# Top-k threshold by bisection: the same eighteen counting passes with another update between them

## The chip, the cores and the metric

The kernel runs on the 8 cores of one Trainium2 chip. Each core runs the same program on its own share of the query rows. The metric is the device time, in microseconds, of the slowest core.

## The reference, cut to what matters

One layer of a hybrid decoder trunk: input projection, causal pooling, sparse attention, cross attention, gated merge, and a mixture of experts. The change touches one step of the sparse attention, the choice of the 256 keys for each query.

```
dots  = einsum('bqhd,bsd->bqhs', qi_b, ki)
score = einsum('bqhs,bqh->bqs', relu(dots), wi_b)      # 4 index heads
score = where(key_pos <= t, score, -inf)
_, idx = top_k(score, 256)
logits = einsum(q_b, k[idx]) * scale;  p = softmax(logits);  out = einsum(p, v[idx])
```

## The kernel before, in words

**The stages.** The first stage (0 to about 1546 us of the span) projects all 8192 tokens to keys and values, and the core's own tokens to queries. The second, called stage C below (1546 to about 3088 us), is the sparse attention. The rest does cross attention, pooling, the gated merge and the experts. The stages are parted by barriers: every engine waits there for every other.

**Stage C.** A core owns 8 blocks of 128 queries, s = 0 to 7. Block s attends to L = 1024 (s + 1) keys. The kernel gathers nothing. It finds, for each query, a threshold that 256 scores reach, turns "below the threshold" into an additive mask, and runs dense attention under this mask. Three functions do it:

- `c_indexer(s)`: for each group of 512 keys, four matmuls (tile psI), four relus on ScalarE (rh) and four VectorE operations that add them up into the score tile sm, 128 queries by L in fp32.
- `c_threshold(s)`: VectorE takes the maximum (hi0) and minimum (m1, m2) of the row, and bisects between them, NITER = 18 times. One iteration has four VectorE instructions: `mid` (the middle), a pass over all L scores that counts those at or above mid (output cjunk, count in cnt), `gew` (the width if the count is at least 256, else 0), and `lo` (the lower bound moves up by gew times a power of two). The count appears in the trace as two instructions, the pass (TENSOR_SCALAR_CACHE_REDUCE) and a read of its accumulator (DVE_READ_ACCUMULATOR). Then, for each 1024 keys, VectorE writes the mask (mb), TensorE transposes it (psM) and ScalarE copies it (maskT).
- `c_attention(s)`: for each of 6 heads and each group of 512 keys, mask and logits on TensorE (psL), the exponential on ScalarE (pT), and the product with the values on TensorE (psO). At the end of each head ScalarE copies the result (osb). Keys and values come by transfers on SP's queue.

**The order.** Each engine runs its instructions in the order in which they were recorded: indexer(0), threshold(0), and then for each s: indexer(s+1), attention(s), threshold(s+1), finalize(s). So VectorE computes threshold(s+1) while TensorE and ScalarE run attention(s). The mask transposes of s+1 stand behind attention(s) in TensorE's queue, and indexer(s+2) stands behind them.

**The waits.** The class `Kern` records each instruction with the buffers that it reads (R) and writes (W), and `_record` and `emit` turn these into semaphore waits, among instructions of the same engine too. A wait is put in only where a semaphore value is needed that this engine has not already waited for. The padding instructions that `_record` knows of are off (`pad_ap` is None).

All instructions are issued from the line L153, so the rows are told apart by tile names. GpSimd (POOL) has nothing to do in stage C before the change.

Of the kernel before, what the change touches and what calls it, by code (L numbers as in the profile page):

```python
# [10 lines left out]
ALU = mybir.AluOpType  # L11
# [12 lines left out]
NITER = 18  # L24
# [140 lines left out]
def build(NS):  # L165
# [6 lines left out]
    K = Kern(nc, es)  # L172
# [41 lines left out]
    def sb(st, name, shape, dt=F32):  # L214
        t = st.enter_context(nc.sbuf_tensor("s_" + name, list(shape), dt))
        return t, Buf(name)
# [105 lines left out]
    for c0 in range(0, 1536, 512):  # L322
        K.dma("pool", BWA, R=[Bw], W=[BWA]).dma_start(
            out=WA[:, :, c0:c0 + 512], in_=w_in[:, C_K + c0:C_K + c0 + 512].rearrange("(k p) c -> p k c", p=128))
    K.dma("pool", BWA, R=[Bw], W=[BWA]).dma_start(
        out=WA[:, :, 1536:1600], in_=w_in[:, C_KI:C_KI + 64].rearrange("(k p) c -> p k c", p=128))
# [153 lines left out]
    stC = ExitStack()  # L480
# [4 lines left out]
    cjunk, Bcjunk = sb(stC, "cjunk", [128, LMAX], U8)  # L485
# [11 lines left out]
    lo, Blo = sb(stC, "lo", [128, 1])  # L497
    w0, Bw0 = sb(stC, "w0", [128, 1])
    mid, Bmid = sb(stC, "mid", [128, 1])
    gew, Bgew = sb(stC, "gew", [128, 1])  # L500
    cnt, Bcnt = sb(stC, "cnt", [128, 32])
    osb2 = [sb(stC, "osb%d" % i, [128, 6, VW]) for i in range(2)]
    rden, Brden = sb(stC, "rden", [128, 6])
    attn_b, Battn_b = sb(stC, "attn_b", [128, 6, 128], BF16)
# [6 lines left out]

    K.dma("sp", Btmask, W=[Btmask]).dma_start(out=tmask[:], in_=tailmask_d[:, :])
    cstate = {"rh": 0, "pt": 0, "kv": 0}

    def c_indexer(s):
        L = 1024 * (s + 1)
        NG = L // 512
        tcol = slice(s * 128, (s + 1) * 128)
        sm, Bsm = sm2[s % 2]
        for g in range(NG):  # L520
            for h in range(4):
                pI, BpI = psI[(g * 4 + h) % 2]
                K.pe(R=[BqiT, BkiT], W=[BpI]).matmul(pI[:, :], lhsT=qiT[:, h, tcol], rhs=kiT[:, g * 512:(g + 1) * 512], start=True, stop=True)
                r_t, Br_t = rh[cstate["rh"] % 4]
                cstate["rh"] += 1
                K.act(R=[BpI], W=[Br_t]).activation(out=r_t[:], in_=pI[:, :], func=AF.Relu)
                dst = sm[:, g * 512:(g + 1) * 512]
                if h == 0:
                    if g >= NG - 2:
                        tg = g - (NG - 2)  # L530
                        K.dve(R=[Br_t, Bsgn, Btmask], W=[Bsm]).scalar_tensor_tensor(
                            out=dst, in0=r_t[:], scalar=sgn[:, s, 0:1], in1=tmask[:, tg * 512:(tg + 1) * 512], op0=ALU.mult, op1=ALU.add)
                    else:
                        K.dve(R=[Br_t, Bsgn], W=[Bsm]).tensor_scalar(dst, r_t[:], sgn[:, s, 0:1], None, op0=ALU.mult)
                else:
                    K.dve(R=[Br_t, Bsgn, Bsm], W=[Bsm]).scalar_tensor_tensor(
                        out=dst, in0=r_t[:], scalar=sgn[:, s, h:h + 1], in1=dst, op0=ALU.mult, op1=ALU.add)

    def c_threshold(s):
        L = 1024 * (s + 1)  # L540
        sm, Bsm = sm2[s % 2]
        maskT, BmaskT = maskT2[s % 2]
        K.dve(R=[Bsm], W=[Bhi0]).tensor_reduce(out=hi0[:], in_=sm[:, 0:L], axis=AX.X, op=ALU.max)
        K.dve(R=[Bsm, Btmask], W=[Bttmp]).scalar_tensor_tensor(
            out=ttmp[:], in0=tmask[:], scalar=-2.0, in1=sm[:, L - 1024:L], op0=ALU.mult, op1=ALU.add)
        K.dve(R=[Bttmp], W=[Bm1]).tensor_reduce(out=m1[:], in_=ttmp[:], axis=AX.X, op=ALU.min)
        if L > 1024:
            K.dve(R=[Bsm], W=[Bm2]).tensor_reduce(out=m2[:], in_=sm[:, 0:L - 1024], axis=AX.X, op=ALU.min)
            K.dve(R=[Bm1, Bm2], W=[Blo]).tensor_tensor(out=lo[:], in0=m1[:], in1=m2[:], op=ALU.min)
        else:  # L550
            K.dve(R=[Bm1], W=[Blo]).tensor_copy(lo[:], m1[:])
        K.dve(R=[Bhi0, Blo], W=[Bw0]).tensor_tensor(out=w0[:], in0=hi0[:], in1=lo[:], op=ALU.subtract)
        K.dve(R=[Bw0], W=[Bw0]).tensor_scalar(w0[:], w0[:], 1.001, 1e-6, op0=ALU.mult, op1=ALU.add)
        K.dve(W=[Bcnt]).memset(cnt[:], 0.0)
        for it in range(NITER):
            sc = 2.0 ** -(it + 1)
            K.dve(R=[Bw0, Blo], W=[Bmid]).tensor_scalar(mid[:], w0[:], sc, lo[:, 0:1], op0=ALU.mult, op1=ALU.add)
            K.dve(R=[Bsm, Bmid, Bcnt], W=[Bcjunk, Bcnt]).tensor_scalar(
                cjunk[:, 0:L], sm[:, 0:L], mid[:, 0:1], None, op0=ALU.is_ge, op1=ALU.add, accum_out=cnt[:, it:it + 1])
            K.dve(R=[Bcnt, Bw0], W=[Bgew]).scalar_tensor_tensor(  # L560
                out=gew[:], in0=cnt[:, it:it + 1], scalar=255.5, in1=w0[:], op0=ALU.is_ge, op1=ALU.mult)
            K.dve(R=[Bgew, Blo], W=[Blo]).scalar_tensor_tensor(
                out=lo[:], in0=gew[:], scalar=sc, in1=lo[:], op0=ALU.mult, op1=ALU.add)
        for pc in range(L // 1024):
            m_t, Bm_t = mb[pc % 2]
            K.dve(R=[Bsm, Blo], W=[Bm_t]).tensor_scalar(
                m_t[:], sm[:, pc * 1024:(pc + 1) * 1024], lo[:, 0:1], -30000.0, op0=ALU.is_lt, op1=ALU.mult)
            for c in range(8):
                K.pe(R=[Bm_t, Bidb], W=[BpsM]).transpose(psM[:, c * 128:(c + 1) * 128], m_t[:, c * 128:(c + 1) * 128], identb[:])
            K.act(R=[BpsM], W=[BmaskT]).copy(maskT[:, pc * 8:(pc + 1) * 8, :].rearrange("p c t -> p (c t)"), psM[:, :])  # L570
# [49 lines left out]

    c_indexer(0)
    c_threshold(0)
    for s in range(NS):
        if s + 1 < NS:
            c_indexer(s + 1)
        c_attention(s)
        if s + 1 < NS:
            c_threshold(s + 1)
        c_finalize(s)
# [47 lines left out]
    for c0 in range(0, 1024, 512):  # L677
        K.dma("pool", BWkv, R=[Bw], W=[BWkv]).dma_start(
            out=Wkv[:, :, c0:c0 + 512], in_=wmkv_d[:, c0:c0 + 512].rearrange("(k p) c -> p k c", p=128))
    K.dma("pool", BWxq, R=[Bw], W=[BWxq]).dma_start(  # L680
        out=Wxq[:], in_=w_in[:, C_XQ:C_XQ + 512].rearrange("(k p) c -> p k c", p=128))
    K.pool(W=[Bvm]).memset(vm[:], 1.0)
    for mtile in range(2):
# [5 lines left out]
            out=mbf[:], in0=m_t[:], scalar=rs[:, 0:1], in1=gmem[:], op0=ALU.mult, op1=ALU.mult)  # L689
# [33 lines left out]
    for i in range(NS):  # L723
        tcol = slice(i * 128, (i + 1) * 128)
        for h in range(4):
# [12 lines left out]
            out=cross_b[:], in0=xo[:, :, 0:128], in1=xrd[:].unsqueeze(2).to_broadcast([128, 4, 128]), op=ALU.mult)  # L738
# [16 lines left out]
    for c0 in (0, 512):  # L755
        w = min(512, 768 - c0)
        K.dma("pool", BWup, R=[Bw], W=[BWup]).dma_start(
            out=Wup[:, :, c0:c0 + w], in_=w_in[:, C_UP + c0:C_UP + c0 + w].rearrange("(k p) c -> p k c", p=128))
# [7 lines left out]
    for cc in range(8):  # L766
# [13 lines left out]
        d = 1  # L780
        wi_ = 0
        while d < (2 << g):
# [7 lines left out]
            out=fin[:, :, 16:144], in0=cur[:, :, 16:144], in1=invcnt[:, g, :].rearrange("p (s t) -> p s t", t=128), op=ALU.mult)  # L790
        K.dve(R=[Bfin, Bu_t], W=[BpTt]).tensor_tensor(
            out=pTt[:, cc, :].rearrange("p (s t) -> p s t", t=128), in0=fin[:, :, 16:144], in1=u_t[:, :, 16:144], op=ALU.subtract)
# [41 lines left out]
    for j in range(KC):  # L834
# [4 lines left out]
        for (o, w) in NTC:  # L839
            for br in range(3):  # L840
                pg_, Bpg_ = psGa[br]
                for kc in range(KC):
# [3 lines left out]
                    out=sg[br][0][:, 0:w], in_=pg_[:, 0:w], func=AF.Sigmoid, bias=bgT[:, br * 16 + j:br * 16 + j + 1], scale=1.0)  # L846
# [51 lines left out]
    for cg in range(4):  # L898
        W_t, BW_t = Wo_[cg % 2]
        K.dma("pool", BW_t, R=[Bw], W=[BW_t]).dma_start(  # L900
            out=W_t[:], in_=wo_d[:, cg * 512:(cg + 1) * 512].rearrange("(k p) c -> p k c", p=128))
# [11 lines left out]
    for i in range(NS):  # L913
# [3 lines left out]
            out=x2n[:], in0=x2, scalar=o_rs[:, 0:1], in1=gffn[:], op0=ALU.mult, op1=ALU.mult)  # L917
# [16 lines left out]
    def bc(ap, shape):  # L934
        return ap.to_broadcast(shape)
# [9 lines left out]
        out=R_("prod")[:], in0=lgE, in1=bc(R_("ohg")[:].unsqueeze(3), [128, NS, 4, 4]), op=ALU.mult)  # L945
    K.dve(R=[B_("prod")], W=[B_("les")]).tensor_reduce(
        out=R_("les")[:], in_=R_("prod")[:].rearrange("p s g j -> p s j g"), axis=AX.X, op=ALU.add)
# [3 lines left out]
        out=R_("le2")[:], in0=R_("oh1")[:], scalar=-1.0e30, in1=R_("les")[:], op0=ALU.mult, op1=ALU.add)  # L951
# [12 lines left out]
        out=comb[:].rearrange("p s (g j) -> p s g j", g=4), in0=bc(R_("cl2")[:].unsqueeze(2), [128, NS, 4, 4]),  # L964
        in1=bc(R_("ohg")[:].unsqueeze(3), [128, NS, 4, 4]), op=ALU.mult)
# [13 lines left out]
    for e in range(NE):  # L979
        Wd_t, BWd_t = Wd[e % 2]  # L980
        a_t, Ba_t = actT[e % 2]
        for fc in range(4):
# [3 lines left out]
                out=Wgu_t[:, :, 0, :], in_=weg_d[e, :, fc * 128:(fc + 1) * 128].rearrange("(k p) c -> p k c", p=128))  # L986
            K.dma("pool", BWgu_t, R=[Bw], W=[BWgu_t]).dma_start(
                out=Wgu_t[:, :, 1, :], in_=weu_d[e, :, fc * 128:(fc + 1) * 128].rearrange("(k p) c -> p k c", p=128))
            if fc == 0:
                K.dma("pool", BWd_t, R=[Bw], W=[BWd_t]).dma_start(  # L990
                    out=Wd_t[:], in_=wed_d[e, :, :].rearrange("(k p) c -> p k c", p=128))
# [12 lines left out]
        for i in range(NS):  # L1004
            for cg in range(4):
                pD, BpD = psD[cg]
                for fc in range(4):
# [4 lines left out]
                    out=dst, in0=pD[:, :], scalar=comb[:, i, e:e + 1], in1=dst, op0=ALU.mult, op1=ALU.add)  # L1012
# [83 lines left out]
```

How the kernel before makes its waits and increments, by code:

```python
                def body(e, ops=ops, ename=ename):  # L135
                    seen = {}
                    for toks, name, a, kw, tok in ops:
                        need = {}
                        for t in toks:
                            if t[0] == "c":
                                key, val = ("c", t[1]), rank[t[1]][t[2]]
                            else:
                                key, val = ("d", t[1]), t[2]
                            if seen.get(key, 0) >= val:
                                continue
                            need[key] = max(need.get(key, 0), val)
                        for key, val in need.items():
                            seen[key] = val
                            sem = self.csem[key[1]] if key[0] == "c" else self.dsem[key[1]][0]
                            e.wait_ge(sem, val)
                        if name is None:
                            continue
                        ins = getattr(e, name)(*a, **kw)
                        if DEBUG_NAMES is not None:
                            DEBUG_NAMES[ins.ins.name] = (ename, name, {k: str(v) for k, v in kw.items() if k.startswith("op") or k == "func"})
                        if tok[0] == "c":
                            if tok[2] in rank[ename]:
                                ins.then_inc(self.csem[ename], 1)
                        else:
                            ins.then_inc(self.dsem[tok[1]][0], 16)
```

## Time and profile before

| | us |
|---|---|
| two runs shown | 5687.05 and 5930.36 (median 5808.71) |
| the profiled execution, its own time | 5690.49 |
| its span, slowest core | 5688.9 (cores: 5659.7 to 5688.9) |
| VectorE busy | 2770.7 |
| the counting passes, 144 in all | 721.8 |

The span runs from the first to the last instruction of the core. Matmuls and weight loads overlap, so busy shares do not add to one. "Idle before" tells how long an engine stood still ahead of an instruction and what released it.

### The profile page before, as it was taken

To read this page: it belongs to the slowest core of one execution; us is meant where nothing else is said; L and a number is where in the kernel's file an instruction comes from. 1 tells how busy PE (TensorE), PEld (TensorE's weight loads), DVE (VectorE), ACT (ScalarE), POOL (GpSimd) and SP (SyncE) were. 2 spreads that over 40 slices of the span, in tenths; PEclk is the share of its full clock that TensorE was granted. 3 is DMA by queue.
4 is the path that set the end of the run, shared out by engine and by line. 5 is a ranking of instruction groups with operands and counts; after the bars stand their busy time and mean duration, and the time that the engine had idled before them with its cause. 6 is when DMAs were issued, how large, how long until landed. Compare 5 with 4: busy or idle time off the path is not lost.

```text
span 5688.9 us, 63537 instructions; the slowest of 8 cores (5659.7 to 5688.9 us)
## 1 busy us (share of the span) xinstructions
PE 4024.3 (71%) x20808; PEld 2040.2 (36%) x20808; DVE 2770.7 (49%) x3241; ACT 1410.2 (25%) x2334; POOL 979.2 (17%) x1220
## 2 busy tenths in 40 slices
PE   3777777773324556556554447997857999999997
PEld 2443434432212233232332223443353444444443
DVE  2666666664688889898800112221122333324323
ACT  2545454442323323424222121111020000000000
POOL 2454444443400000000000001221001111111110
PEclk9888888886655555555555768998958999999998
DMA  5222222224101223232335225876507765765671
GB/s 109 71 75 75 82 75 82 75 70 100 49 24 56 61 78 93 60 100 70 91 116 147 32 36 52 75 72 110 116 1 90 89 76 62 86 78 66 80 84 65
DMA packets 572962, 430.45 MB, mean 76 GB/s; under 512 B 437120, under 2 KB 493312, under 8 KB 561024
## 3 DMA queue, kind: packets, MB, share of 16 engines
q0 software_dynamic: 439056, 163.38, 25.3%
q1 hardware_dynamic: 133584, 263.00, 15.2%
q8 instruction: 175, 2.87, 0.2%
q14 instruction: 147, 1.20, 0.1%
HBM read 545.26 MB, written 44.43 MB: 104 GB/s over the span
## 4 chain that ended last, share of the span: by engine, by line
PE 49%; DVE 26%; ACT 9%; issue 7%; DMA 6%; POOL 1%; DVEq 1%; ACTq 0%; POOLq 0%; SPq 0%
PE p_psGU L153 15%; DVE s_cjunk L153 10%; PE p_psD L153 7%; PE p_psGa L153 6%; DVE s_ang L153 5%; PE p_psA L153 5%; PE p_psL L153 3%; PE p_psBr L153 2%; DMA s_WA<-w_in 2%; PE p_psW L153 2%; ACT s_pT L153 2%; PE p_psO L153 2%; ACT s_xb L153 2%; DVE s_sm L153 1%; ACT s_rh L153 1%
## 5 line engine op out<-in xcount | busy, mean ns | idle before, releaser
L153 PE MATMUL p_psA<-s_WA,s_xT 128*128 128x512 bf16 (+3 forms) x4480 | 845.0, 350 | 127.5 <-DMA s_WA<-w_in 119.8
L153 PE MATMUL p_psGU<-s_h2T,s_Wgu 128*128 128x512 bf16 x4096 | 891.2, 380 | 31.9 <-DMA s_Wgu<-w_e_up 31.9
L153 DVE TENSOR_SCALAR_CACHE_REDUCE s_cjunk<-s_sm,s_mid 128x1024 uint8<-128x1024 f32 (+7 forms) x144 | 721.8, 5012 | 18.6 <-DVE s_mid L153 1.0
L153 PEld LDWEIGHTS p_psA<-s_WA,s_xT 128*128 128x128 bf16 x4480 | 383.9, 101 | 575.7 <-issue 228.7
L153 PEld LDWEIGHTS p_psGU<-s_h2T,s_Wgu 128*128 128x128 bf16 x4096 | 401.7, 98 | 518.5 <-issue 38.3
L153 PE MATMUL p_psO<-s_Vp,s_pT 128*128 128x132 bf16 x1728 | 258.5, 305 | 411.3 <-ACT s_pT L153 411.3
L153 DVE TENSOR_TENSOR s_actT<-s_sil,p_psGU 128x512 bf16<-128x512 f32 x128 | 88.1, 688 | 821.2 <-PE p_psGU L153 821.2
L153 PE MATMUL p_psD<-s_Wd,s_actT 128*128 128x512 bf16 x2048 | 444.6, 379 | 17.9 <-DVE s_actT L153 17.9
L153 ACT ACTIVATE s_pT<-p_psL 128x512 bf16<-128x512 f32 x432 | 257.9, 597 | 727.9 <-PE p_psL L153 727.7
L153 DVE SCALAR_TENSOR_TENSOR s_acc<-p_psD,s_comb,s_acc 128x512 f32<-128x512 f32 x512 | 384.4, 751 | 82.0 <-PE p_psD L153 28.8
L153 ACT ACTIVATE s_sil<-p_psGU 128x512 f32<-128x512 f32 x128 | 76.4, 597 | 1242.0 <-PE p_psGU L153 1242.0
L153 PE MATMUL p_psT<-s_identb,s_xb 128*128 128x128 bf16 x1168 | 125.9, 292 | 349.3 <-DVE s_xb L153 318.2
L153 PE MATMUL p_psGa<-s_hT,s_Wg 128*128 128x512 bf16 x1536 | 338.4, 380 | 26.5 <-DMA s_Wg<-w_in 26.5
L153 ACT ACT_TABLE_LOAD x152 | 195.0, 1283 | 621.9 <-DVE s_ss L153 511.4
L153 PEld LDWEIGHTS p_psO<-s_Vp,s_pT 128*128 128x128 bf16 x1728 | 152.8, 127 | 514.1 <-issue 514.1
L153 POOL TENSOR_TENSOR s_rtmp<-s_kn,s_cs 128x384 f32<-128x384 f32 x288 | 286.6, 995 | 46.3 <-POOL s_kn L153 15.3
L153 PEld LDWEIGHTS p_psD<-s_Wd,s_actT 128*128 128x128 bf16 x2048 | 199.2, 98 | 263.3 <-issue 25.4
L153 PE MATMUL p_psL<-s_qT,s_KTp 128*128 128x128 bf16 x1728 | 273.0, 312 | 4.7 <-DMA s_KTp<-KT_scr 4.7
L153 POOL DMA_DIRECT2D s_Wkv<-w_mem_kv x2 | 2.4, 1176 | 1587.4 <-DMA aT_scr<-s_aTst 1544.8
L153 PE MATMUL p_psL<-s_maskT,s_identb 128*128 128x512 bf16 x432 | 272.8, 631 | 0.7 <-ACT s_maskT L153 0.7
L153 PEld LDWEIGHTS p_psL<-s_qT,s_KTp 128*128 128x128 bf16 x1728 | 219.9, 148 | 125.1 <-issue 125.1
L153 DVE RECIPROCAL s_rs<-s_sd 128x1 f32<-128x1 f32 x73 | 12.0, 164 | 494.5 <-ACT s_sd L153 494.5
(196 smaller groups left out, 4776.9 us busy)
## 6 DMA issues: line engine op xcount, KB each, us to landing
s_xt<-x_all SPq DMA_DIRECT2D x64, 1024.0 KB, 5.0
s_Vp<-V_scr SPq DMA_DIRECT2D x216, 264.0 KB, 2.8
s_KTp<-KT_scr SPq DMA_DIRECT2D x216, 256.0 KB, 2.8
s_Wgu<-w_e_gate POOLq DMA_DIRECT2D x64, 512.0 KB, 8.5
s_Wgu<-w_e_up POOLq DMA_DIRECT2D x64, 512.0 KB, 6.6
s_Wd<-w_e_down POOLq DMA_DIRECT2D x16, 2048.0 KB, 17.1
s_Wg<-w_in POOLq DMA_DIRECT2D x48, 512.0 KB, 6.8
V_scr<-s_Vst SPq DMA_DIRECT2D x16, 792.0 KB, 8.3
```

The lines of the kernel that those rows point to most:

```text
L153: ins = getattr(e, name)(*a, **kw)
```

## The change

Instead of carrying `lo` and `w0` and computing `mid` from them, the new code keeps the next test point as a difference of two numbers, b - a. Before the loop, GpSimd fills a table pw with the powers 2^-(it+2), once, and VectorE computes from it two tables of 18 widths, wt = pw * w0 and wt2 = 2 * wt, for each block. The lower bound is first moved down a little and the width is made larger to match. In the loop there are three VectorE instructions: the counting pass, which now tests `sm - a >= b`; the new b from the old a, the old b and wt, which does not need the count; and the new a, which is wt2 if the count is at least 256 and else 0. The counting pass becomes a scalar_tensor_tensor: it has sm and the one-column tile b, broadcast over L, as its two tensor inputs, and a as its per-partition scalar. The zeroing of cnt is gone. After the loop one more instruction computes lo.

```diff
+    K.pool(W=[Bzcol]).memset(zcol[:], 0.0)
+    for it in range(NITER):
+        K.pool(W=[Bpw]).memset(pw[:, it:it + 1], float(2.0 ** -(it + 2)))
...
-        K.dve(R=[Bw0], W=[Bw0]).tensor_scalar(w0[:], w0[:], 1.001, 1e-6, op0=ALU.mult, op1=ALU.add)
-        K.dve(W=[Bcnt]).memset(cnt[:], 0.0)
+        K.dve(R=[Bw0], W=[Bgew]).tensor_scalar(gew[:], w0[:], 0.01, 1e-6, op0=ALU.mult, op1=ALU.add)
+        K.dve(R=[Blo, Bgew], W=[Blo]).tensor_tensor(out=lo[:], in0=lo[:], in1=gew[:], op=ALU.subtract)
+        K.dve(R=[Bw0], W=[Bw0]).tensor_scalar(w0[:], w0[:], 1.011, 2e-6, op0=ALU.mult, op1=ALU.add)
+        K.dve(R=[Bpw, Bw0], W=[Bwt]).tensor_scalar(wt[:], pw[:], w0[:, 0:1], None, op0=ALU.mult)
+        K.dve(R=[Bwt], W=[Bwt2]).tensor_scalar(wt2[:], wt[:], 2.0, None, op0=ALU.mult)
+        K.dve(R=[Blo, Bwt2], W=[bb[0][1]]).tensor_tensor(out=bb[0][0][:], in0=lo[:], in1=wt2[:, 0:1], op=ALU.add)
+        a_prev, Ba_prev = zcol, Bzcol
         for it in range(NITER):
-            sc = 2.0 ** -(it + 1)
-            K.dve(R=[Bw0, Blo], W=[Bmid]).tensor_scalar(mid[:], w0[:], sc, lo[:, 0:1], op0=ALU.mult, op1=ALU.add)
-            K.dve(R=[Bsm, Bmid, Bcnt], W=[Bcjunk, Bcnt]).tensor_scalar(
-                cjunk[:, 0:L], sm[:, 0:L], mid[:, 0:1], None, op0=ALU.is_ge, op1=ALU.add, accum_out=cnt[:, it:it + 1])
-            K.dve(R=[Bcnt, Bw0], W=[Bgew]).scalar_tensor_tensor(
-                out=gew[:], in0=cnt[:, it:it + 1], scalar=255.5, in1=w0[:], op0=ALU.is_ge, op1=ALU.mult)
-            K.dve(R=[Bgew, Blo], W=[Blo]).scalar_tensor_tensor(
-                out=lo[:], in0=gew[:], scalar=sc, in1=lo[:], op0=ALU.mult, op1=ALU.add)
+            b_t, Bb_t = bb[it % 2]
+            b_n, Bb_n = bb[(it + 1) % 2]
+            a_n, Ba_n = aa[it % 2]
+            K.dve(R=[Bsm, Ba_prev, Bb_t], W=[Bcjunk, Bcnt]).scalar_tensor_tensor(
+                out=cjunk[:, 0:L], in0=sm[:, 0:L], scalar=a_prev[:, 0:1], in1=b_t[:, 0:1].to_broadcast([128, L]),
+                op0=ALU.subtract, op1=ALU.is_ge, accum_out=cnt[:, it:it + 1])
+            K.dve(R=[Ba_prev, Bb_t, Bwt], W=[Bb_n]).scalar_tensor_tensor(
+                out=b_n[:], in0=a_prev[:], scalar=wt[:, it:it + 1], in1=b_t[:], op0=ALU.subtract, op1=ALU.add)
+            K.dve(R=[Bcnt, Bwt2], W=[Ba_n]).tensor_scalar(a_n[:], cnt[:, it:it + 1], 255.5, wt2[:, it:it + 1], op0=ALU.is_ge, op1=ALU.mult)
+            a_prev, Ba_prev = a_n, Ba_n
+        b_f, Bb_f = bb[NITER % 2]
+        K.dve(R=[Ba_prev, Bb_f, Bwt2], W=[Blo]).scalar_tensor_tensor(
+            out=lo[:], in0=a_prev[:], scalar=wt2[:, NITER - 1:NITER], in1=b_f[:], op0=ALU.subtract, op1=ALU.add)
```

## Rows read from the trace of the kernel before

**Rows 1.** The page: its first line, and the chain that ended last, by line.

```profile
span 5688.9 us, 63537 instructions; the slowest of 8 cores (5659.7 to 5688.9 us)
...
PE p_psGU L153 15%; DVE s_cjunk L153 10%; PE p_psD L153 7%; PE p_psGa L153 6%; DVE s_ang L153 5%; PE p_psA L153 5%; PE p_psL L153 3%; PE p_psBr L153 2%; DMA s_WA<-w_in 2%; PE p_psW L153 2%; ACT s_pT L153 2%; PE p_psO L153 2%; ACT s_xb L153 2%; DVE s_sm L153 1%; ACT s_rh L153 1%
```

**Rows 2.** Windows: stretch, length, busy of PE, PEld, DVE, ACT, POOL, clock, DMA share, GB/s.

```profile
1546.00:2844.00 1298.00, 684.28 (x3631) 373.45 (x3632) 1128.10 (x1121) 412.96 (x708) 0.00 (x0) 0.50 0.24 71
...
3088.00:5689.00 2601.00, 2166.86 (x10120) 1026.81 (x10120) 731.99 (x1006) 259.27 (x444) 282.34 (x263) 0.90 0.57 74
```

**Rows 3.** Waits in 1546 to 2844: us in total, times, longest.

```profile
PE p_psM L153 <- DVE s_mb L153: 191.3, 7, 50.3
```

**Rows 4.** Timeline (start, length, engine), end of attention(5) and threshold(6).

```profile
2555.80 0.27 ACT L153 COPY s_osb<-p_psO 128x132 f32<-128x132 f32 x1 [0.83 <-PE p_psO L153]
2559.30 0.08 DVE L153 DVE_READ_ACCUMULATOR s_cjunk<-s_sm,s_mid 128x1 f32 x1
...
2560.09 1.42 DVE L153 TENSOR_SCALAR s_mb<-s_sm,s_lo 128x1024 bf16<-128x1024 f32 x2 [0.18 <-DVE s_lo L153]
...
2560.99 1.01 PE L153 MATMUL p_psM<-s_identb,s_mb 128*128 128x128 bf16 x8 [5.28 <-DVE s_mb L153]
```

**Rows 5.** The same view, end of threshold(7) and attention(6).

```profile
2824.73 1.42 DVE L153 TENSOR_SCALAR s_mb<-s_sm,s_lo 128x1024 bf16<-128x1024 f32 x2 [0.18 <-DVE s_lo L153]
...
2827.55 1.06 PE L153 MATMUL p_psM<-s_identb,s_mb 128*128 128x128 bf16 x8
```

**Rows 6.** Timeline of VectorE: start of threshold(7) and its first iteration.

```profile
2648.79 0.16 DVE L153 TENSOR_TENSOR s_w<-s_hi,s_lo 128x1 f32<-128x1 f32 x1
2649.06 0.15 DVE L153 TENSOR_SCALAR s_w<-s_w 128x1 f32<-128x1 f32 x1
...
2649.32 0.21 DVE L153 TENSOR_SCALAR s_mid<-s_w,s_lo 128x1 f32<-128x1 f32 x1
2649.66 8.75 DVE L153 TENSOR_SCALAR_CACHE_REDUCE s_cjunk<-s_sm,s_mid 128x8192 uint8<-128x8192 f32 x1
2658.33 0.08 DVE L153 DVE_READ_ACCUMULATOR s_cjunk<-s_sm,s_mid 128x1 f32 x1
2658.53 0.16 DVE L153 SCALAR_TENSOR_TENSOR s_gew<-s_cnt,s_w 128x1 f32<-128x1 f32 x1
2658.79 0.16 DVE L153 SCALAR_TENSOR_TENSOR s_lo<-s_gew,s_lo 128x1 f32<-128x1 f32 x1
2659.06 0.21 DVE L153 TENSOR_SCALAR s_mid<-s_w,s_lo 128x1 f32<-128x1 f32 x1
2659.39 8.75 DVE L153 TENSOR_SCALAR_CACHE_REDUCE s_cjunk<-s_sm,s_mid 128x8192 uint8<-128x8192 f32 x1
```

**Rows 7.** Groups by form, VectorE: names, shapes, count, busy us, mean ns, idle before.

```profile
L153 DVE SCALAR_TENSOR_TENSOR s_sm<-s_rh,s_sgn,s_sm 128x512 f32<-128x512 f32 x216 | 162.3, 751 | 23.7 <-ACT s_rh L153 1.9
L153 DVE TENSOR_SCALAR_CACHE_REDUCE s_cjunk<-s_sm,s_mid 128x8192 uint8<-128x8192 f32 x18 | 157.4, 8746 | 2.2
...
L153 DVE TENSOR_TENSOR s_kn<-s_Ksb,s_fac 128x768 f32<-128x768 f32 x72 | 69.0, 959 | 12.9 <-DVE s_fac L153 12.8
...
L153 DVE TENSOR_SCALAR_CACHE_REDUCE s_cjunk<-s_sm,s_mid 128x1024 uint8<-128x1024 f32 x18 | 23.0, 1279 | 2.6 <-DVE s_mid L153 0.5
...
L153 DVE SCALAR_TENSOR_TENSOR s_ttmp<-s_tmask,s_sm 128x1024 f32<-128x1024 f32 x8 | 9.7, 1215 | 0.0
```

**Rows 8.** Timeline of VectorE, first stage: a short instruction and one behind it.

```profile
1477.28 0.16 DVE L153 SCALAR_TENSOR_TENSOR s_aw<-s_wis,s_sgn 128x4 f32<-128x4 f32 x1 [0.17 <-DVE s_sgn L153]
1477.36 1.17 DVE L153 SCALAR_TENSOR_TENSOR s_ang<-s_invf,s_posO,s_offs 128x192 f32<-128x192 f32 x1
```

**Rows 9.** GpSimd's last instruction ahead of stage C, and threshold(0) on VectorE.

```profile
1543.24 0.61 POOL L153 TENSOR_TENSOR s_kir<-s_itmp,s_aw 128x256 bf16<-128x256 f32 x1 [0.27 <-POOL s_itmp L153]
...
1561.63 0.15 DVE L153 TENSOR_SCALAR s_w<-s_w 128x1 f32<-128x1 f32 x1
```

**Rows 10.** Groups by form, GpSimd: a memset of one column.

```profile
L170 POOL MEMSET const-float32-1.0<- 128x1 f32 x1 | 0.1, 108 | 0.0
```

More of the change, by code:

```diff
@@ L501, in build @@
     cnt, Bcnt = sb(stC, "cnt", [128, 32])
+    pw, Bpw = sb(stC, "pw", [128, NITER])
+    wt, Bwt = sb(stC, "wt", [128, NITER])
+    wt2, Bwt2 = sb(stC, "wt2", [128, NITER])
+    zcol, Bzcol = sb(stC, "zcol", [128, 1])
+    bb = [sb(stC, "bb%d" % i, [128, 1]) for i in range(2)]
+    aa = [sb(stC, "aa%d" % i, [128, 1]) for i in range(2)]
     osb2 = [sb(stC, "osb%d" % i, [128, 6, VW]) for i in range(2)]
```

## The prediction, made before the changed kernel ran

> **What bounds the kernel now.** I read the page's chain of waits first. The counting passes stand in it with 10% of the span, in second place [rows 1], though they are only 721.8 us of VectorE's busy time: about 570 of these 722 us lie on the path. The rest of the chain is other stages, which the change leaves alone. Next, the windows: in the stretch of the thresholds, 1546 to 2844 us, VectorE is busy 1128 of 1298 us, TensorE 684 and ScalarE 413, at a granted clock of 0.50, which is the lower level, 1.2 GHz [rows 2]. VectorE bounds this stretch, but not in every block, and that decides what the change is worth. The view of waits gives the slack: TensorE stood idle for the mask (psM waiting for mb) 7 times, 191.3 us in all [rows 3]. There are 8 thresholds, so seven end later than the work beside them, and one does not. The timeline names it. Threshold(0) has nothing beside it and makes the longest wait, 50.3 us [rows 3]. Attention(s) grows faster with s than threshold(s+1), so the waits shrink block by block down to 5.28 us for threshold(6) [rows 4]. For threshold(7) the first mask is started at 2824.73, but the transposes start at 2827.55 without idle time, behind the last matmuls of attention(6) [rows 5]. There TensorE and ScalarE set the end.
>
> So a shortening of x us per threshold gives 6x from thresholds 0 to 5, at most 5.3 from threshold(6), and nothing from threshold(7).
>
> **One iteration, before.** From the start of one pass to the start of the next it is 2659.39 - 2649.66 = 9.73 us [rows 6]. The accumulator read starts 8.67 us into it; from there gew comes 0.20 later, lo 0.26, mid 0.27, the next pass 0.33. These four steps, 1.06 us, are a serial chain: each instruction waits for the one ahead.
>
> **One iteration, after.** The new chain is read, (b), a, pass.
> - The update of b needs only a and b of the round before, and the pass in front of it has already waited for both, so it carries no new wait. What an instruction without a wait costs I take from a pair of the first stage [rows 8]: the second starts 0.08 us after the start of a 0.16 us instruction, a 0.08 us overlap. So b starts about 0.07 after the read; with its pointer scalar I give it mid's 0.21 us.
> - The update of a waits for the count, which by then is done (gew started 0.20 after the read), and starts behind b, 0.14 later: 0.21 after the read.
> - a has the form of mid (tensor_scalar, one pointer scalar), and the pass waits for it as it did for mid: 0.34.
>
> Sum 0.55 in place of 1.06; I take a saving of 0.50. The unknown is how b and a overlap. At best b is hidden whole under the wait for the count: 0.20 + 0.34, saving 0.53. At worst b costs as much as a waited-for instruction, 0.20 + 0.34 + 0.34, saving 0.19. I take the near-best end since the pair shows just this case [rows 8], an instruction without a wait behind a short one.
>
> The Trainium skill, "VectorE: DVE Perf Modes", sections "The DRAIN you can't avoid" and "Rules for kernel authors", speaks against this: a Vector instruction starts only when the pipe of the last is empty, semaphore or not, and one should reduce the count of operations rather than of waits. By it the gain would be that of one small instruction fewer in each iteration. The pair of the first stage speaks against its strict form [rows 8].
>
> **The pass itself.** It changes from a tensor_scalar with accumulator to a scalar_tensor_tensor with accumulator and two fp32 inputs. The old form costs (8746 - 1279) / 7168 = 1.042 ns for each element, and 212 ns fixed [rows 7]. A scalar_tensor_tensor with two fp32 SBUF inputs takes 1215 ns for 1024 elements, and 751 for 512: again 1.042 a piece (533 + 218) [rows 7]. A broadcast input costs nothing extra either: 959 ns for 768 elements with the factor broadcast [rows 7]. So I cost the new form at 5 ns more, 0.1 us per threshold. No row shows this operation with an accumulator, and that is the large unknown. Its lower bound is zero, since no two-input row is faster than one element in 1.042 ns. For the upper bound I take one more cycle for each element, as if the sum took a turn of its own; it is the first rival. I take the lower end because three rows of two-input operations lie there.
>
> **Around the loop.** Before, from w's subtraction to the first pass, 2649.66 - 2648.79 = 0.87 us. After: subtraction to gew 0.27, to lo 0.27, w without a wait 0.10, to wt 0.26, to wt2 0.34 (a pointer scalar, as mid), to b 0.27, to the pass 0.27, in all 1.78: 0.91 more. Zeroing cnt goes, inside the 0.87. At the end, from the read to mb it was 2560.09 - 2559.30 = 0.79 [rows 4]; now 0.21 + 0.34 + 0.34 = 0.89, 0.10 more. The loop has 17 full iterations between first and last pass.
>
> Saving per threshold: 17 x 0.50 - 0.91 - 0.10 - 0.10 = 7.4 us.
>
> **GpSimd.** 19 one-column memsets at the start of stage C, once. 0.11 us each [rows 10] and at most the 0.27 us wait of a dependent instruction [rows 9] make 7.2 us. GpSimd is free from 1543.9, the barrier falls near 1546, and the first reader of pw comes behind w at 1561.63 [rows 9]: ended by 1554, cover 7 us. Were each to cost 1 us instead, threshold(0) would start some 4 us later. GpSimd's later transfers wait for the end of stage C, far behind. No transfer is added or moved, and SP's queue is untouched. TensorE, once idle for the mask, simply gets it earlier; the transposes, the copies and the next indexer follow as before.
>
> **Sum.** 6 x 7.4 = 44.4, and threshold(6) gives 5.3 of its 7.4, together 50 us. From the profiled execution's 5690.5 us this gives **5641 us**, 0.9% less. The two runs shown lie at 5687 and 5930: the profiled one is at the lower, and their median, 5809, is 2% above it. An execution like the upper one would by the same 50 us be about 5880.
>
> **Rivals.**
>
> 1. *The new pass takes two cycles for each element.* Place: all 144 passes. For it: no row shows a scalar_tensor_tensor with an accumulator, and now two streams are read and a sum kept. Against: without the sum it runs at one [rows 7], and the old form with the sum too. Price: 1.042 x 1024 x 18 = 19.2 us for each 1024 keys, times 36 for the eight blocks = 691. Less 8 x 7.4 saved and some 2.8 of slack at threshold(7) [rows 5], it is +629: 6320 us. It turns slower than before once the pass costs more than 0.09 ns extra per element (58 / 691 of a cycle), and slower by 2% from about 0.26 ns. The Trainium skill, "Vector Engine (DVE) Microarchitecture Reference", section "Points that are easy to get wrong", says this of the operation: with two non-bf16 SBUF sources the throughput halves, both read ports being used and none left for reading back the accumulator. The rows without accumulator contradict it as a general rule; with one, no row here tests it. Chance 0.12.
>
> 2. *The small instructions do not overlap.* With b at a full step, 17 x 0.19 - 1.1 = 2.1 us per threshold, times 7: 15 us, 5676. With just one small step of 0.27 gone per iteration, 17 x 0.27 - 1.0 = 3.6, times 7: 25 us, 5665; this is what the skill's counting rule would give. For it: short instructions that wait all show 0.26 to 0.34. Against: the pair of the first stage [rows 8]. Chance of both 0.20.
>
> 3. *More than 2% faster.* All of the 1.06 us per iteration removed from the seven thresholds would be 7 x 18 x 1.06 = 134 us less the cap, so 114 us can't come from here; it would take a higher granted clock for TensorE in stage C, and nothing there changes its work. Chance 0.04.
>
> 4. *A dearer broadcast or a slower start,* a mixed case above 2%: 0.03.
>
> My forecast has the remaining 0.61.
>
> **How the numbers follow.** About 2% is what a measurement of this kernel can tell from no change. The forecast and rival 2 are both within it: same 0.81. Slower 0.15, faster 0.04. The range: lower end 5622, the best bound (0.53, 53 us) and 0.3% of spread between executions; upper end 5885, which takes in rival 2 (5676) and an execution like the upper of those shown, and leaves out rival 1. The likeliest case's own range is 5622 to 5695.
>
> **What would show it.** The pass at 8192 keys: 8.75 us if the step is right, about 17.3 if rival 1 holds. From the accumulator read to the next pass: 0.55 right, 0.8 to 0.9 for rival 2. Pass to pass at 8192 keys: 9.2. TensorE's wait for the mask: six or seven waits, near 140 us in all, threshold(6)'s close to zero. Threshold(7) would end about 10 us ahead of attention(6), and attention(7) keep its pace. The prediction is wrong if the pass changes its rate, if GpSimd's memsets hold up threshold(0), or if TensorE's clock leaves 0.50 in this stretch.

## The result and the profile after

The changed kernel took 5777.95 us in the median of 12 runs (5632.58 to 5982.41); the kernel before, 5832.67 us in the median of 10 (5686.78 to 6086.48). The ratio of comparable runs is 0.9903, 95% interval 0.9888 to 0.9919: about 1% faster, and clear of noise. In many executions of either kernel the cores of one die, or of both, get a lower granted clock in the stages outside the attention (0.754 against 0.778 over the span in one run of the changed kernel, where they take 5751 to 5801 us and the others 5607 to 5633), and the medians hold such executions while the ratio leaves them out. The profiled execution took 5635.59 us, against 5690.49 before: 54.9 us less, where 50 were forecast.

The page of the changed kernel, its first line and the chain by line, beside [rows 1]:

```profile
span 5634.0 us, 62872 instructions; the slowest of 8 cores (5602.8 to 5634.0 us)
...
PE p_psGU L153 15%; DVE s_cjunk L153 8%; PE p_psD L153 7%; PE p_psGa L153 6%; DVE s_ang L153 6%; PE p_psA L153 4%; PE p_psL L153 4%; ACT s_pT L153 3%; PE p_psO L153 3%; PE p_psBr L153 2%; DMA s_WA<-w_in 2%; DVE s_sm L153 2%; PE p_psW L153 2%; ACT s_xb L153 2%; DMA s_Wkv<-w_mem_kv 1%
```

The passes lost two points of share although each takes as long as before. Threshold(6) has left the path, and attention's rows (psL, pT, psO) have gained a point each: in one block the bound moved from VectorE to attention, on TensorE and ScalarE.

Windows of the changed kernel, stage C and the stages behind it, beside [rows 2] (stretch, length, busy of PE, PEld, DVE, ACT, POOL, clock, DMA share, GB/s):

```profile
1546.40:2794.00 1247.60, 672.70 (x3586) 374.67 (x3643) 1105.96 (x1017) 415.12 (x710) 1.82 (x19) 0.50 0.25 74
3033.00:5634.00 2601.00, 2152.50 (x9939) 1027.40 (x10120) 731.92 (x1007) 259.31 (x444) 282.78 (x263) 0.90 0.57 74
```

The clock is where it was (0.50 and 0.90), and the stages behind stage C, from the first Wkv transfer to the end of the span, take 2600.0 us (5634.0 - 3034.0; before 5688.9 - 3088.6 = 2600.3). The whole gain lies in stage C.

The start of threshold(7) in the changed kernel, on VectorE's timeline, beside [rows 6]:

```profile
2594.34 0.16 DVE L153 TENSOR_TENSOR s_w<-s_hi,s_lo 128x1 f32<-128x1 f32 x1
2594.60 0.15 DVE L153 TENSOR_SCALAR s_gew<-s_w 128x1 f32<-128x1 f32 x1
2594.86 0.16 DVE L153 TENSOR_TENSOR s_lo<-s_lo,s_gew 128x1 f32<-128x1 f32 x1
2594.94 0.15 DVE L153 TENSOR_SCALAR s_w<-s_w 128x1 f32<-128x1 f32 x1
2595.19 0.24 DVE L153 TENSOR_SCALAR s_wt<-s_pw,s_w 128x18 f32<-128x18 f32 x1
2595.53 0.18 DVE L153 TENSOR_SCALAR s_wt<-s_wt 128x18 f32<-128x18 f32 x1
2595.82 0.16 DVE L153 TENSOR_TENSOR s_bb<-s_lo,s_wt 128x1 f32<-128x1 f32 x1
2596.08 8.75 DVE L153 SCALAR_TENSOR_TENSOR s_cjunk<-s_sm,s_zcol,s_bb 128x8192 uint8<-128x8192 f32 x1
```

From w's subtraction to the first pass: 1.74 us (0.87 before; 1.78 forecast). Each step that waits costs 0.25 to 0.34, and the one that doesn't (the second s_w, which had nothing new to wait for) 0.08. The pass takes 8.75 us.

The last iteration of threshold(7), its end, and TensorE and ScalarE beside it, in the changed kernel:

```profile
2752.20 8.75 DVE L153 SCALAR_TENSOR_TENSOR s_cjunk<-s_sm,s_aa,s_bb 128x8192 uint8<-128x8192 f32 x1
2760.87 0.08 DVE L153 DVE_READ_ACCUMULATOR s_cjunk<-s_sm,s_aa,s_bb 128x1 f32 x1
2760.87 0.21 DVE L153 SCALAR_TENSOR_TENSOR s_bb<-s_aa,s_wt,s_bb 128x1 f32<-128x1 f32 x1
2761.06 0.21 DVE L153 TENSOR_SCALAR s_aa<-s_cnt,s_wt 128x1 f32<-128x1 f32 x1
2761.38 0.22 DVE L153 SCALAR_TENSOR_TENSOR s_lo<-s_aa,s_wt,s_bb 128x1 f32<-128x1 f32 x1
2761.78 1.42 DVE L153 TENSOR_SCALAR s_mb<-s_sm,s_lo 128x1024 bf16<-128x1024 f32 x2 [0.18 <-PE p_psL L153]
...
2773.11 1.06 PE L153 MATMUL p_psM<-s_identb,s_mb 128*128 128x128 bf16 x8
2773.40 0.27 ACT L153 COPY s_osb<-p_psO 128x132 f32<-128x132 f32 x1 [0.84 <-PE p_psO L153]
```

The update of b has the start time of the accumulator read; a follows 0.19 after the read, which is where gew stood before; the reader of a follows 0.32 later. From the read to that reader 0.51, where it was 1.06. And VectorE starts the first mask 11.3 us before TensorE can use it (2773.11 - 2761.78), where it was 2.8 us [rows 5]. This is the part of the gain that is lost.

TensorE's wait for the mask in the changed kernel, beside [rows 3] (us in total, times, longest):

```profile
PE p_psM L153 <- DVE s_mb L153: 136.0, 6, 41.5
```

Six waits, one fewer, and 191.3 - 136.0 = 55.3 us less: the gain of the kernel, read from one line. Of these, 5.28 are threshold(6)'s whole wait [rows 4], and the other six lost 50.0, 8.3 us each in the mean. Block by block, from TensorE's timeline, the waits of thresholds 0 to 6 were 50.3, 41.0, 34.8, 27.0, 20.4, 12.5 and 5.3 us, and those of thresholds 0 to 5 are now 41.5, 33.0, 26.5, 18.8, 12.1 and 4.0: 8.0 to 8.8 less in each.

### The profile page after: what moved, and what is told of

Its sections match the earlier page's. It is cut to its first block, busy times and chain, and to the rows that moved or that the text cites. A ratio compares the mean times of both kernels' runs of the same rounds, so it can differ in the third digit from the quotient of the medians.

```text
span 5634.0 us, 62872 instructions; the slowest of 8 cores (5602.8 to 5634.0 us)
## 1 busy us (share of the span) xinstructions
PE 3971.1 (70%) x20451; PEld 2040.9 (36%) x20808; DVE 2749.2 (49%) x3137; ACT 1410.8 (25%) x2334; POOL 982.9 (17%) x1239
## 4 chain that ended last, share of the span: by engine, by line
PE 50%; DVE 24%; ACT 10%; issue 8%; DMA 6%; POOL 1%; DVEq 0%; ACTq 0%; POOLq 0%; SPq 0%
PE p_psGU L153 15%; DVE s_cjunk L153 8%; PE p_psD L153 7%; PE p_psGa L153 6%; DVE s_ang L153 6%; PE p_psA L153 4%; PE p_psL L153 4%; ACT s_pT L153 3%; PE p_psO L153 3%; PE p_psBr L153 2%; DMA s_WA<-w_in 2%; DVE s_sm L153 2%; PE p_psW L153 2%; ACT s_xb L153 2%; DMA s_Wkv<-w_mem_kv 1%
## 5 line engine op out<-in xcount | busy, mean ns | idle before, releaser
L153 PE MATMUL p_psA<-s_WA,s_xT 128*128 128x512 bf16 (+3 forms) x4376 | 819.5, 346 | 145.2 <-DMA s_WA<-w_in 119.0
L153 DVE SCALAR_TENSOR_TENSOR s_cjunk<-s_sm,s_aa,s_bb 128x1024 uint8<-128x1024 f32 (+7 forms) x136 | 682.3, 5017 | 15.2 <-DVE s_aa L153 1.4
L153 POOL TENSOR_TENSOR s_rtmp<-s_kn,s_cs 128x384 f32<-128x384 f32 x288 | 287.1, 997 | 46.3 <-POOL s_kn L153 15.3
L153 PEld LDWEIGHTS p_psT<-s_identb,s_xb 128*128 128x128 bf16 x1168 | 110.0, 135 | 373.7 <-issue 373.1
```

The costliest lines, as they stand in the source:

```text
L153: ins = getattr(e, name)(*a, **kw)
```

## The experiments

Spans are of the slowest core. The runs are compared by stage C, from the issue of the tmask transfer to the issue of the first Wkv transfer, which closes the stage; its granted clock is 0.50 on every core in every run. Before the change this stretch is 1542.5 us, after it 1487.5, on the slowest core. Over the eight cores of one execution it lies between 1541.9 and 1543.1 before and between 1487.2 and 1489.0 after, so differences of one or two us between runs say nothing. The two ends in the changed kernel, and in the kernel before (tile rows: duration in ns, then first and last start):

```profile
L153 SPq DMA_DIRECT2D s_tmask<-tailmask x1: 334/334/334, 1546.5 to 1546.5; - x1
L153 POOL DMA_DIRECT2D s_Wkv<-w_mem_kv x2: 1142/1179/1216, 3034.0 to 3078.3; - x2
```

```profile
L153 SPq DMA_DIRECT2D s_tmask<-tailmask x1: 334/334/334, 1546.1 to 1546.1; - x1
L153 POOL DMA_DIRECT2D s_Wkv<-w_mem_kv x2: 1140/1176/1213, 3088.6 to 3132.5; - x2
```

**The update of b is made to wait.**

```diff
-            K.dve(R=[Ba_prev, Bb_t, Bwt], W=[Bb_n]).scalar_tensor_tensor(
+            K.dve(R=[Ba_prev, Bb_t, Bwt, Bcnt], W=[Bb_n]).scalar_tensor_tensor(
```

> The changed kernel with one dependency more: the update of b is made to wait for the count, which it does not need. The number of instructions and their forms stay. Theory A (the gain comes from the missing wait: b runs in the 0.19 us in which a waits for the count): from the accumulator read to the next pass 0.19 + 0.19 + 0.32 = 0.70 us in place of 0.51, so 18 x 0.19 = 3.4 us per threshold; six thresholds lie on the path and threshold(6) has 3.2 us to spare, in all 21 us: span about 5655 us against 5634. Theory B (only the number of instructions counts, waits cost nothing): 0.51 us as before, span 5634.

Measured: span 5650.6 us, stage C 1501.5, 14.0 more than in the changed kernel (12.3 to 15.0 core by core); waits for the mask 149.5 in place of 136.0. Its VectorE timeline in threshold(0), one iteration:

```profile
1569.46 1.28 DVE L153 SCALAR_TENSOR_TENSOR s_cjunk<-s_sm,s_aa,s_bb 128x1024 uint8<-128x1024 f32 x1
1570.68 0.08 DVE L153 DVE_READ_ACCUMULATOR s_cjunk<-s_sm,s_aa,s_bb 128x1 f32 x1
1570.86 0.22 DVE L153 SCALAR_TENSOR_TENSOR s_bb<-s_aa,s_wt,s_bb 128x1 f32<-128x1 f32 x1
1571.00 0.20 DVE L153 TENSOR_SCALAR s_aa<-s_cnt,s_wt 128x1 f32<-128x1 f32 x1
1571.31 1.28 DVE L153 SCALAR_TENSOR_TENSOR s_cjunk<-s_sm,s_aa,s_bb 128x1024 uint8<-128x1024 f32 x1
```

With the same instructions, 0.63 us from the read to the next pass in place of 0.51: theory B falls. Theory A is right in direction and its size was off, 14 us for 21: I had charged the update of a with a second 0.19, but b has now done the waiting for both, and a starts 0.14 after b.

**No update of b at all.** The loop's b keeps its first value, and the bound computed behind the loop uses it too.

```diff
-            b_t, Bb_t = bb[it % 2]
+            b_t, Bb_t = bb[0]
...
-            K.dve(R=[Ba_prev, Bb_t, Bwt], W=[Bb_n]).scalar_tensor_tensor(
-                out=b_n[:], in0=a_prev[:], scalar=wt[:, it:it + 1], in1=b_t[:], op0=ALU.subtract, op1=ALU.add)
```

> The changed kernel without the update of b in the loop (b keeps its first value, so the thresholds are not those of the reference). Theory A (b is hidden under the wait of a for the count): from the accumulator read to the next pass still 0.19 + 0.32 = 0.51 us, span 5634 within a few us. Theory B (each instruction costs its own step of 0.14 to 0.27 us, wait or not): 0.24 to 0.37 us, so 2.5 to 4.9 us less per threshold and 15 to 29 us less in all, span 5605 to 5619.

Measured: span 5637.0, stage C 1487.5, waits 135.7. Threshold(0) on VectorE:

```profile
1569.46 0.08 DVE L153 DVE_READ_ACCUMULATOR s_cjunk<-s_sm,s_aa,s_bb 128x1 f32 x1
1569.65 0.21 DVE L153 TENSOR_SCALAR s_aa<-s_cnt,s_wt 128x1 f32<-128x1 f32 x1
1569.97 1.29 DVE L153 SCALAR_TENSOR_TENSOR s_cjunk<-s_sm,s_aa,s_bb 128x1024 uint8<-128x1024 f32 x1
```

a starts 0.19 after the read with or without b in front of it. The update of b costs nothing: it fills the time in which a waits for the count.

**a first, then b.** The two calls change places.

> The changed kernel with the two updates in the other order: a, then b. Same instructions, same data dependencies. Theory A (what counts is what lies behind the count's wait): read to a 0.19, a to b 0.13 without a wait, b to the pass 0.32, in all 0.64 in place of 0.51 us; 18 x 0.13 = 2.3 us per threshold, six on the path, 14 us: span about 5648. Theory B (count of instructions and chain depth alone): 0.51 us, span 5634.

Measured: stage C 1502.5, 15.0 more than in the changed kernel (12.7 to 15.0 core by core, 13.9 in the middle); waits 149.8, 13.8 more. The span, 5749.1 us, is no test of the 5648 that was expected: 4246.6 us of it lie outside stage C, against 4146.5 in the changed kernel. In threshold(0):

```profile
1568.01 0.08 DVE L153 DVE_READ_ACCUMULATOR s_cjunk<-s_sm,s_aa,s_bb 128x1 f32 x1
1568.20 0.21 DVE L153 TENSOR_SCALAR s_aa<-s_cnt,s_wt 128x1 f32<-128x1 f32 x1
1568.33 0.21 DVE L153 SCALAR_TENSOR_TENSOR s_bb<-s_aa,s_wt,s_bb 128x1 f32<-128x1 f32 x1
1568.64 1.28 DVE L153 SCALAR_TENSOR_TENSOR s_cjunk<-s_sm,s_aa,s_bb 128x1024 uint8<-128x1024 f32 x1
```

0.13 from a to b, 0.63 in all, as theory A had it (0.64, 14 us). The position of b, ahead of the waiting instruction, is worth as much as freedom from the wait.

**The new form of the pass alone**, in the kernel before.

```diff
-            K.dve(R=[Bsm, Bmid, Bcnt], W=[Bcjunk, Bcnt]).tensor_scalar(
-                cjunk[:, 0:L], sm[:, 0:L], mid[:, 0:1], None, op0=ALU.is_ge, op1=ALU.add, accum_out=cnt[:, it:it + 1])
+            K.dve(R=[Bsm, Bmid, Bcnt, Bzcol], W=[Bcjunk, Bcnt]).scalar_tensor_tensor(
+                out=cjunk[:, 0:L], in0=sm[:, 0:L], scalar=zcol[:, 0:1], in1=mid[:, 0:1].to_broadcast([128, L]),
+                op0=ALU.subtract, op1=ALU.is_ge, accum_out=cnt[:, it:it + 1])
```

> The kernel before with only the counting pass changed to the new form (scalar_tensor_tensor, mid broadcast as second input, a zero column as scalar); mid, gew and lo stay. Theory A (the new form of the pass is neutral): 8.75 us at 8192 keys, 1.28 us at 1024, 5 ns more per pass, read to next pass still 1.06 us; span 5689 within a few us. Theory B (part of the gain comes from the form of the pass or from its release): read to next pass or the pass itself shorter, span lower by over 10 us.

Measured: span 5694.4, stage C 1542.4 against 1542.5, waits 191.0 against 191.3. The pass by form (count, busy us, mean ns):

```profile
L153 DVE SCALAR_TENSOR_TENSOR s_cjunk<-s_sm,s_zcol,s_mid 128x8192 uint8<-128x8192 f32 x18 | 157.5, 8752 | 2.0
L153 DVE SCALAR_TENSOR_TENSOR s_cjunk<-s_sm,s_zcol,s_mid 128x1024 uint8<-128x1024 f32 x18 | 23.1, 1285 | 2.3 <-DVE s_mid L153 0.4
```

6 ns more per pass, (8752 - 1285) / 7168 = 1.042 ns for each element. And one iteration of threshold(0), from the accumulator read to the next pass:

```profile
1569.91 0.08 DVE L153 DVE_READ_ACCUMULATOR s_cjunk<-s_sm,s_zcol,s_mid 128x1 f32 x1
...
1570.96 1.28 DVE L153 SCALAR_TENSOR_TENSOR s_cjunk<-s_sm,s_zcol,s_mid 128x1024 uint8<-128x1024 f32 x1
```

1.05 us, as in the kernel before. The pass is neutral, and all of the gain is in what stands between passes.

**Attention shortened, in the kernel before and in the changed one.** Head 5 attends to the first 1024 keys only. The same edit in both:

```diff
+            Lh = 1024 if h == 5 else L
+            NCH = Lh // 128
-            for p0 in range(0, L, PIECE):
-                pw = min(PIECE, L - p0)
+            for p0 in range(0, Lh, PIECE):
+                pw = min(PIECE, Lh - p0)
```

> The kernel before with head 5 of the attention cut to the first 1024 keys (its output is not the reference's), so that attention(s) is shorter by 2 s groups of 2.4 us each. It lifts the cap that attention sets for thresholds 6 and 7. Theory A (cap): attention(7) is 14 groups or 33.6 us shorter, threshold(7) now ends last and gives back the 2.0 us that it was behind; TensorE waits for the mask in all 8 blocks; span about 5653. Its counterpart is the changed kernel with the same cut; the difference of the two is the test: theory A gives 8 x 8.3 = 66 us. Theory B (no cap; the change gives the same 55 us wherever attention ends): difference 55 us.

> The changed kernel with the same cut of head 5 (its output is not the reference's). Theory A (cap lifted, all eight thresholds on the path, 8.3 us each): TensorE waits for the mask in 8 blocks, span 66 us under that of the kernel before with the same cut, about 5587. Theory B (no cap): 55 us under it, about 5598.

Measured: spans 5654.9 and 5586.7, stage C 1506.8 and 1443.6. TensorE's wait for the mask, first in the kernel before with the cut, then in the changed one with the cut:

```profile
PE p_psM L153 <- DVE s_mb L153: 290.5, 8, 50.4
```

```profile
PE p_psM L153 <- DVE s_mb L153: 224.2, 8, 41.5
```

All eight thresholds now end last, and the waits differ by 66.3 us, theory A's 8 x 8.3, against 55.3 without the cut. So attention(5) and attention(6) hid 11 us of what VectorE saved. The spans differ by 68.2 us and the lengths of stage C by 63.2, because the two slowest cores are different ones, 0 and 6. In the second run cores 3 and 6 take 1443.1 and 1443.6 us for stage C and the other six 1440.9 to 1441.5; with core held against the same core, the difference is 64.0 to 67.5 us, 65.5 in the middle. On core 6 the extra time lies in attention(7), 230.1 us from the first transposes to the stage's end; why it is longer there stays open.

**A cheaper lower bound.** At least 256 scores reach the minimum of any 256 of them, so the minimum over the first 256 keys is a valid bound in blocks 1 to 7.

```diff
-        K.dve(R=[Bsm, Btmask], W=[Bttmp]).scalar_tensor_tensor(
...
-        if L > 1024:
-            K.dve(R=[Bsm], W=[Bm2]).tensor_reduce(out=m2[:], in_=sm[:, 0:L - 1024], axis=AX.X, op=ALU.min)
-            K.dve(R=[Bm1, Bm2], W=[Blo]).tensor_tensor(out=lo[:], in0=m1[:], in1=m2[:], op=ALU.min)
+        if L > 1024:
+            K.dve(R=[Bsm], W=[Blo]).tensor_reduce(out=lo[:], in_=sm[:, 0:256], axis=AX.X, op=ALU.min)
```

> The changed kernel with a cheaper lower bound for blocks 1 to 7: the minimum over the first 256 keys in place of the minimum over all (256 scores reach their own minimum, so it is a valid bound, and a tighter one). It takes ttmp, two reductions and one combining instruction out of VectorE: 2.2 + 1.07 s us for block s. Theory A (VectorE sets the end in blocks 0 to 5, by the slack that is left): 3.3 + 4.4 + 5.4 + 6.5 us for blocks 1 to 4, 4.0 of 7.6 for block 5, nothing for 6 and 7: 24 us, about 5612. Theory B (all VectorE time in blocks 1 to 7 is on the path): 3.3 to 9.7 us each, 45 us, about 5590.

Measured: span 5613.5, stage C 1462.5, 25.0 us less than in the changed kernel. The waits for the mask:

```profile
PE p_psM L153 <- DVE s_mb L153: 111.2, 5, 41.5
```

24.8 us less, and threshold(5)'s wait is gone: theory A's 24. Ratio to the kernel before 0.9836 (0.9782 to 0.9889). Once more:

> The kernel with the cheaper lower bound once more, with more rounds, for a narrower interval. Theory A (the slack per block): stage C 25 us shorter than in the changed kernel, in all 79 us under the kernel before, ratio 0.986. Theory B (all VectorE time on the path): 100 us under it, ratio 0.982.

Measured: stage C 1462.6 us, waits of 111.1 us in all, lowest run 5609.34, that of the kernel before beside it 5688.59 (79.3 more, where theory A had 79 and theory B 100). It gave no interval for the ratio.

**Ten iterations in place of 18.**

```diff
-NITER = 18
+NITER = 10
```

> The changed kernel with 10 iterations in place of 18 (the thresholds are coarser, so the set of keys is not exactly the reference's). VectorE has 8 x (8 x 1.72 + 28 x 1.07) = 349 us less to do. Theory A (each block gives at most the time that TensorE waited for its mask: 41.5, 33.0, 26.5, 18.8, 12.1, 4.0 us): 13.8 + 22.3 + 26.5 + 18.8 + 12.1 + 4.0 = 97 us, span about 5537. Theory B (the share of the chain tells what shortening is worth: the passes have 8% of the span, about 450 of their 682 us, so two thirds of any cut): 230 us, span about 5404.

Measured: stage C 1389.0, 98.5 us less than in the changed kernel. Cores 0 to 3 took 5520.6 to 5536.2 us, where 5537 was expected; the span, 5727.4 us, is of core 6, and 4338.4 us of it lie outside stage C. The waits that are left:

```profile
PE p_psM L153 <- DVE s_mb L153: 38.2, 2, 27.8
```

By theory A 27.7 (41.5 - 13.8) and 10.7 (33.0 - 22.3) are left; the longest is 27.8, and the other 10.4. VectorE's busy time fell by 343 us (2749.2 to 2406.4), and the stage by 98: theory B, which took the worth of a cut from the chain's share, expected 230, over twice as much.

**Both: the cheaper bound and 16 iterations.**

> The version with the cheaper lower bound and 16 iterations in place of 18; the bracket, narrower at the start by the tighter bound, ends at most four times as wide. Theory A (slack left per block after the cheaper bound: 41.5, 29.7, 22.1, 13.4, 5.6, 0 us): two iterations of 1.72 + 1.07 s us give 3.4 + 5.6 + 7.7 + 9.8 us in blocks 0 to 3, 5.6 of 12.0 in block 4, nothing beyond: 32 us, about 5580, 0.981 of the kernel before. Theory B (all VectorE time of the thresholds on the path): 8 x 3.44 + 28 x 2.13 = 87 us, about 5525.

Measured: stage C 1430.6 us, 31.9 less than with the cheaper bound alone, four waits of 79.6 us in all; lowest run 5576.95, that of the kernel before beside it 5686.55. Once more:

> The kernel with the cheaper lower bound and 16 iterations once more, for an interval. Theory A: 24 and 32 us less than the changed kernel, 5580, ratio 0.981. Theory B (all VectorE time of the thresholds on the path): 5525, ratio 0.972.

Measured: ratio to the kernel before 0.9862 (0.9763 to 0.9961), lowest run 5580.64. Stage C is 1430.7 us long (1543.1 to 2973.8), and the waits are the same:

```profile
L153 SPq DMA_DIRECT2D s_tmask<-tailmask x1: 334/334/334, 1543.1 to 1543.1; - x1
L153 POOL DMA_DIRECT2D s_Wkv<-w_mem_kv x2: 1140/1176/1213, 2973.8 to 3016.9; - x2
```

This version is faster than the kernel before: the interval ends below 1. Against the changed kernel the intervals overlap; there the lowest runs (5577 and 5581 us against 5633) and the stage's length (1430.6 and 1430.7 against 1487.5) speak for it, and the stage's length also ranks it ahead of the one with 18 iterations (1462.5 and 1462.6). Its threshold is coarser by up to a factor of four.

## Why the prediction was right, and where it was wrong

**What failed: the base of the sum.** The 50 us were subtracted from the profiled execution's 5690.5 us, and 5641 was put down as the time, though the median shown was 5808.7. Held against that median, 5641 says 2.9% faster; the medians moved by 0.94% (5832.67 to 5777.95), the comparable runs by 0.97%. The step "From the profiled execution's 5690.5 us this gives 5641 us, 0.9% less" had the change right and the level wrong: the 50 us subtracted from the median give 5759, 19 us from the 5777.95 measured. The next sentence named the gap of 2% and left it to the upper end of the range. The time lies in the range only through that end, which was put there for "an execution like the upper of those shown"; the likeliest case's own range, 5622 to 5695, misses it. The runs since show that the spread of the two runs shown was no accident: of the ten of the kernel before, four lie between 5687 and 5695 us and six between 5818 and 6086; of the twelve of the changed one, five between 5633 and 5639 and seven between 5774 and 5982. A single profiled execution from the lower part does not give the median of such a set. Nor is it more than luck that the medians moved by 54.7 us, so close to the 54.9 of the profiled executions: both stand just above a gap of over 120 us, and one more execution below it would have moved either by over 70 us.

**The steps of the mechanism held.**
- *The slack by block.* Seven waits before, six after; six blocks gave 8.0 to 8.8 each and threshold(6) its 5.3. The pair with the shortened attention shows that the cap is real (66.3 against 55.3), and ten iterations show that it also holds for a large cut.
- *The iteration.* Forecast 0.55 from the read to the next pass, measured 0.51: b starts with the read and not 0.07 behind it, a starts 0.19 after the read, not 0.21, and its reader 0.32 after it, not 0.34. So 0.54 saved, not 0.50, and with the start of the loop 0.87 longer (forecast 0.91) and its end 0.12 longer (2761.78 - 2760.87 = 0.91 in place of 0.79; forecast 0.10), 17 x 0.54 - 0.87 - 0.12 = 8.2 us per threshold where I had 7.4. These 0.8 us, six times, are the 5 us between 50 and 55.
- *The overlap of b.* Rival 2 is refuted. Taking b out changed nothing (stage C 1487.5 both times), and making b wait, at the same count, cost 14 us. So the Trainium skill's rule in "VectorE: DVE Perf Modes" (section "Rules for kernel authors"), to reduce the count of operations and not of waits, does not hold in this loop. The page is less strict than the prediction has it: its section "The DRAIN you can't avoid" also says that a next instruction that is not held starts earlier. The trace fits that, with b at the start time of the accumulator read.
- *The pass.* Neutral, with an accumulator too. Rival 1 is refuted: the runs show 1.042 ns for each element with two fp32 sources and the sum. The Trainium skill's statement in "Vector Engine (DVE) Microarchitecture Reference" (section "Points that are easy to get wrong"), that two non-bf16 SBUF sources halve the throughput, does not hold for this form, in which one of the two sources is a single column broadcast; no run has two full-width sources together with an accumulator.
- *GpSimd's memsets.* They ran from 1546.74 to 1550.86, 4.1 us where 7.2 were put down, and threshold(0) read the table at 1562.47:

```profile
1546.74 0.10 POOL L153 MEMSET s_zcol<- 128x1 f32 x1 [2.54 <-issue]
...
1549.24 1.62 POOL L153 MEMSET s_pw<- 128x1 f32 x8 [0.41 <-POOL s_pw L153]
...
1562.47 0.24 DVE L153 TENSOR_SCALAR s_wt<-s_pw,s_w 128x18 f32<-128x18 f32 x1
```

  That is 11.6 us to spare, and nothing was held up: threshold(0)'s first small instruction (s_w) starts 15.1 us behind the issue of the tmask transfer, 15.3 before the change. Rival 3 (a higher clock in stage C) did not come: 0.50 again.
- *Slips in the sums.* From the prediction's own terms the best saving per iteration is 0.52 and not 0.53 (1.06 - 0.54), and the worst 0.18 and not 0.19. In rival 3 the 134 us for seven thresholds, less the cap at threshold(6), are 120 and so above the 114 they are held against; with the loop's 17 iterations they are 113. None of these moves the forecast.

## What to carry to other kernels

Price a cut on an engine by the waits of the engine that stands behind it, block by block, and not by its share in the chain: each block gives at most its own wait. Here the change of one line, TensorE's waits for the mask, equals the change of stage C to within 1.2 us in every variant, and to within 3.1 us in the pair with the shortened attention; and worked out beforehand from the waits left, it gave 24 us for the cheaper bound, 97 for ten iterations and 32 for 16, where 25.0, 98.5 and 31.9 were measured. It does not give the cost of an instruction: the 21 us for the waiting b were 14. In a serial chain of small instructions, put an instruction that needs nothing new directly ahead of the one that waits; there it was free, and behind it it cost 0.12 us in each iteration. And give a forecast on the base on which it will be read: where the runs shown spread by 4%, a difference from one profiled execution has to be put on their median too.

## What the runs showed of the hardware that was not expected

- The waiting is done by the first instruction that needs the count and not again. In the iterations shown a dependent step costs 0.18 to 0.20 us behind the accumulator read and 0.25 to 0.34 behind a small instruction, one without a new wait 0.08 behind a 0.16 us instruction and 0.13 to 0.14 behind a 0.21 us one. The order of two independent updates alone moved stage C by about 14 us (12.7 to 15.0 core by core).
- An update with no new wait starts at the same recorded time as the accumulator read before it (both 2760.87), earlier than the 0.07 us behind it that I had assumed.
